# Expert weights on two DMA queues: the down chunks issued by GpSimd, the gate and up chunks by the sync engine

**Profiler page.** The page is one execution under the profiler, slowest core; times in us unless marked ns, Lnnn a source line. Parts: engine busy times, 40 slices in busy tenths (PEclk is TensorE's granted clock), DMA queues, the critical chain, the costliest instruction groups (busy, mean ns, idle before and its releaser), DMA issues.

```text
span 1325.9 us, 17149 instructions
## 1 busy us (share of the span) xinstructions
PE 1257.9 (95%) x6471; PEld 549.1 (41%) x6472; DVE 486.9 (37%) x962; ACT 252.0 (19%) x440; POOL 44.1 (3%) x66
## 2 busy tenths in 40 slices
PE   5999999997999999999999999999899999999996
PEld 4665654653433343334333333333333333343332
DVE  2623544466323332324233422232233223342334
ACT  1131124462111111111111111111111111111112
POOL 2000003402000000000000000000000000000000
PEclk9989999997999999999999999999999999999998
DMA  9513126136999557995999999999999979999994
GB/s 324 201 64 128 64 80 214 48 123 254 427 428 428 225 245 299 429 411 204 426 427 430 428 429 430 428 428 430 428 430 428 427 303 371 430 427 429 430 429 182
DMA packets 43400, 436.31 MB, mean 329 GB/s; under 512 B 5717, under 2 KB 6861, under 8 KB 18806
## 3 DMA queue, kind: packets, MB, share of 16 engines
q1 hardware_dynamic: 39376, 429.41, 77.7%
q0 software_dynamic: 2080, 6.48, 1.5%
q10 hardware_dynamic: 1926, 0.18, 0.1%
HBM read 432.33 MB, written 3.72 MB: 329 GB/s over the span
## 4 chain that ended last, share of the span: by engine, by line
PE 67%; DMA 28%; DVE 2%; issue 1%; ACT 1%; ACTq 0%; SPq 0%; DVEq 0%
DMA ring<-in_w_gate_up_dram 28%; PE PS L1723 27%; PE PS L1758 11%; PE PS L1244 7%; PE PS L1253 5%; PE PS L1685 4%; PE PS L1657 3%; PE PS L1206 3%; PE PS L1255 1%; PE PS L1540 1%; PE PS L1514 1%; PE PS L1711 1%; PE PS L1395 1%; DMA gffn<-in_norm_ffn_g_dram 1%; PE PS L1381 1%
## 5 line engine op out<-in xcount | busy, mean ns | idle before, releaser
L1723 PE MATMUL PS<-ring,r 128*64 128x512 f32 x2304 | 522.8, 597 | 29.1 <-DMA ring<-in_w_gate_up_dram 28.9
L1723 PEld LDWEIGHTS PS<-ring,r 128*64 128x64 f32 x2304 | 158.2, 137 | 335.7 <-issue 271.5
L1758 PE MATMUL PS<-ring,r 128*64 128x512 f32 x1152 | 255.2, 595 | 0.3
L1118 DVE SCALAR_TENSOR_TENSOR r<-PS,gprev,r 128x512 f32<-128x512 f32 (+1 forms) x222 | 152.5, 741 | 117.5 <-PE PS L1685 117.5
L1758 PEld LDWEIGHTS PS<-ring,r 128*64 128x64 f32 x1152 | 82.3, 137 | 148.3 <-issue 148.3
L1185 DVE TENSOR_TENSOR yy<-PS,yy 128x512 fp32r<-128x512 f32 x36 | 24.9, 691 | 253.4 <-ACT yy L717 253.4
L708 ACT ACTIVATE r<-r 128x512 f32<-128x512 f32 x36 | 22.7, 629 | 488.5 <-DVE r L1171 488.5
L1171 DVE TENSOR_SCALAR r<-PS 128x512 f32<-128x512 f32 x36 | 24.9, 691 | 232.0 <-PE PS L1723 232.0
L1206 PE MATMUL PS<-ident,r 128*128 128x128 f32 (+5 forms) x490 | 81.5, 297 | 14.8 <-DMA gffn<-in_norm_ffn_g_dram 12.5
L1244 PE MATMUL PS<-r,ring 128*128 128x323 f32 x320 | 88.9, 435 | 0.2 <-DVE r L755 0.2
L1206 PEld LDWEIGHTS PS<-ident,r 128*128 128x128 f32 (+5 forms) x490 | 62.2, 184 | 40.0 <-issue 20.3
(11 more groups left out here) (295 smaller groups left out, 770.0 us busy)
## 6 DMA issues: line engine op xcount, KB each, us to landing
ring<-in_w_gate_up_dram SPq DMA_DIRECT2D x128, 2048.0 KB, 19.2
ring<-in_w_down_dram SPq DMA_DIRECT2D x64, 2048.0 KB, 19.0
ring<-in_w_in_dram SPq DMA_DIRECT2D x8, 2048.0 KB, 18.4
ring<-in_w_out_dram SPq DMA_DIRECT2D x3, 2048.0 KB, 7.7
r<-in_x_prompt_dram SPq DMA_DIRECT2D x2, 512.0 KB, 4.0
r<-in_x_prompt_dram POOLq DMA_DIRECT2D x2, 512.0 KB, 4.8
r<-bias_table_clipped SPq DMA_DIRECT2D x4, 256.0 KB, 7.2
out_dram<-r SPq DMA_DIRECT2D x2, 512.0 KB, 2.7
```

Of the source, the lines that this page charges most:

```text
L1118: v.scalar_tensor_tensor(xx, PS[0:rows, out_banks(t)[h], :], gprev[0:rows, t:t + 1], xx, ALU.mult, ALU.add)\
L1723: last = mm(PS[64 * h:64 * h + 64, m, :], xt[:, k % 4, k // 4, :], w[:, kk, D * m + 512 * h:D * m + 512 * h + 512], start=False, stop=(k = ...
L1758: last = mm(PS[64 * h:64 * h + 64, 2, :], at[:, kk, c, :], w[:, kk, 512 * h:512 * h + 512], start=(c == 0 and kk == 0), stop=(c == 1 and k ...
```

**Timings so far.**

| what | before |
|---|---|
| time, median of 3 | 1328.42 us |
| profiled execution, its span | 1327.67 us, 1325.9 us |
| TensorE busy | 1257.9 us (95%) |
| gate and up products (L1723), busy | 522.8 us, 2304 matmuls |
| TensorE idle ahead of them, for `w_gate_up` | 28.9 us |
| down products (L1758), busy | 255.2 us, 1152 matmuls; idle ahead of them 0.3 us |
| sync engine's queue q1 | 429.41 MB |
| GpSimd's queue q0 | 6.48 MB |
| chain that ended last | PE 67%, DMA 28% |

**Task.**

```python
logits = (xt @ w_router + b_router).astype(jnp.float32)
top_val, top_idx = lax.top_k(logits, TOP_K)          # 4 of 32
gates = jax.nn.softmax(top_val, axis=-1)
...
def expert_block(args):
    xb, e = args
    gu = xb @ w_gate_up[e] + b_gate_up[e]            # 1024 -> 2048
    gate = jnp.minimum(gu[:, :D_FF], SWIGLU_LIMIT)
    up = jnp.clip(gu[:, D_FF:], -SWIGLU_LIMIT, SWIGLU_LIMIT)
    act = (up + 1) * gate * jax.nn.sigmoid(gate * SWIGLU_ALPHA)
    return act @ w_down[e] + b_down[e]               # 1024 -> 1024
```

**Patch.** The two down chunks of each expert leave the sync engine's list and are issued by GpSimd, on its queue, with a semaphore of their own for each chunk. The waits for the slots are the same as before, and so are the slots, the sizes and the layout. For the first expert both wait for the output projection (`OUT_PARTS`). TensorE waits on the new semaphores ahead of the down products.

```diff
+        d_full = [sem(f"d_full{c}") for c in range(DN_CHUNKS)]
...
             def load_expert(e, c):
-                if c < GU_CHUNKS:
-                    w, h, k0, k = w_gate_up[0], c // 2, 2 * (c % 2), 2
-                else:
-                    w, h, k0, k = w_down[0], c - GU_CHUNKS, 0, 4
-                rows = w[bass.ds(e, 1)].rearrange("a (h p k) n -> p (a h) k n", h=2, p=128)
-                load(EXPERT_SLOT[c], k, rows[:, h, k0:k0 + k, :])
-
-            for c in range(GU_CHUNKS + DN_CHUNKS):
+                rows = w_gate_up[0][bass.ds(e, 1)].rearrange("a (h p k) n -> p (a h) k n", h=2, p=128)
+                load(EXPERT_SLOT[c], 2, rows[:, c // 2, 2 * (c % 2):2 * (c % 2) + 2, :])
+
+            for c in range(GU_CHUNKS):
...
-            used = ["gs_used", "gs_used1", "gs_used2", "gu_mm", "ds_used", "d_mm"]
+            used = ["gs_used", "gs_used1", "gs_used2", "gu_mm"]
             with sp.Fori(1, NE) as e:
                 first = sp.value_load(before[0:1, bass.ds(e, 1)], min_val=1, max_val=MAX_BLOCKS)
-                for c in range(GU_CHUNKS + DN_CHUNKS):
+                for c in range(GU_CHUNKS):
...
+            def load_down(e, c):
+                rows = w_down[0][bass.ds(e, 1)].rearrange("a (h p k) n -> p (a h) k n", h=2, p=128)
+                pool.dma_start(ring[:, EXPERT_SLOT[GU_CHUNKS + c], :].rearrange("p (k n) -> p k n", k=4), rows[:, c, :, :])\
+                    .then_inc(d_full[c], 16)
+
+            pool.wait_ge(s["out_mm"], OUT_PARTS)
+            for c in range(DN_CHUNKS):
+                load_down(0, c)
             pool.wait_ge(s["ktv_out"], 6 * 16)
             pool.wait_ge(s["gates_held"], 1)
             pool.dma_start(gfin, norm_final_g.rearrange("(a n) -> a n", a=1).to_broadcast([128, D])).then_inc(s["gfin_in"], 16)
+            pool.wait_ge(s["route_ready"], 1)
+            with pool.Fori(1, NE) as e:
+                first = pool.value_load(before[0:1, bass.ds(e, 1)], min_val=1, max_val=MAX_BLOCKS)
+                for c in range(DN_CHUNKS):
+                    pool.wait_ge(s[("ds_used", "d_mm")[c]], first)
+                    load_down(e, c)
...
-                    pe.wait_ge(w_full[EXPERT_SLOT[i]], expert_arrival(i) + 16 * e)
+                    pe.wait_ge(d_full[c], 16 * (e + 1))
```

More of the change, by code:

```diff
@@ L291, in load_expert @@
             def load_expert(e, c):
-                if c < GU_CHUNKS:
-                    w, h, k0, k = w_gate_up[0], c // 2, 2 * (c % 2), 2
-                else:
-                    w, h, k0, k = w_down[0], c - GU_CHUNKS, 0, 4
-                rows = w[bass.ds(e, 1)].rearrange("a (h p k) n -> p (a h) k n", h=2, p=128)
-                load(EXPERT_SLOT[c], k, rows[:, h, k0:k0 + k, :])
-            for c in range(GU_CHUNKS + DN_CHUNKS):
+                rows = w_gate_up[0][bass.ds(e, 1)].rearrange("a (h p k) n -> p (a h) k n", h=2, p=128)
+                load(EXPERT_SLOT[c], 2, rows[:, c // 2, 2 * (c % 2):2 * (c % 2) + 2, :])
+            for c in range(GU_CHUNKS):
                 slot = EXPERT_SLOT[c]
-                wait_used(max(range(slot, FRONT, FRONT_SLOTS)) if slot < FRONT_SLOTS else N_IN)
+                wait_used(max(range(slot, FRONT, FRONT_SLOTS)))
                 load_expert(0, c)
```

**Outcome.** Change in run time: +2.1%.

The change made the kernel slower: 1353.76 us (median of 4 runs, 1349.90 to 1362.03) against 1327.62 us for the kernel before beside it (1325.38 to 1329.94), a ratio of 1.0212 with a 95% interval of 1.0188 to 1.0235. The profiled execution took 1355.87 us, its span 1354.2 us, 28.3 us more than the profiled span of before.

A forecast was written before the change was run, and what follows sets the result against it. The prediction took the DMA engines to bound the kernel in long runs of one-block experts. Losses of 8 us, 8 us and 0 to 4 us summed to some 17 us over 1328.4, giving 1345 us, range 1327 to 1360.

The forecast's parts named there:

- the order of arrival: In full stretches, down chunks take about half the engines and land early; the fourth gate chunk lands up to 9.8 us later.
- The step: A load on GpSimd's queue does not wait behind the sync engine's: 512 KB landed after 8.9 us, sync chunks took 18.4.
- No gain of bandwidth: In long runs of one-block experts the engines are full at 428 GB/s, so a second queue finds no free engine time.
- The prediction's other side: Two queues keep the engines fuller, shortening the 28.9 us of gate-chunk waits by a third: 1319 us; chance of faster 0.11.
- The loss at the end of the long run: At 1050 us, the same late fourth gate chunk as in the last block was to cost 8 us more.
- The loss at the end of the kernel: In the last block, 11.4 us of work stands behind what lands last, at about 1306 instead of 1296.7; taken as 8 us.
- that of the two short runs: The two short runs before the long one reach this point barely if at all: 0 to 4 us.
- the point: The predicted time of the whole kernel after the change, 1345 us, with a chance of 0.75 for slower.

**Why the prediction was right, and which terms were off.**

An expert's weights are six chunks of 2 MB: four gate and up chunks, then two down chunks. Where experts are loaded one behind the other the DMA engines are full or come to be; such a run ends where a block uses an expert that is already there. Of the 36 blocks, two short runs end at blocks 5 and 11, a long one at block 28 and the last one at block 36; a single expert loaded between the two short runs added nothing.

**The main cause, as predicted, is the order of arrival.** Two queues share the DMA engines, and a chunk that is needed later takes half of them from chunks that are needed sooner. The kernel went from 1327.62 to 1353.76 us. After the change the two queues had 53.9% and 52.0% of the engines while both had work, the down chunks landed in 14.3 us instead of 19.0, and all of TensorE's 41.1 us of waits for expert chunks stood ahead of the fourth gate and up chunk. With all six chunks put on GpSimd's queue, so that one queue again delivered them in the order of use, the kernel took 1327.03 us, 1.0005 (0.9984 to 1.0025) of the kernel before: GpSimd as the issuer costs nothing here that can be told from the noise; it is the split that costs. With two gate and up chunks on GpSimd in place of the two down chunks, the same split with another chunk overtaken, it took 1339.05 us, 12.6 us lost in place of 26.1, and the waits moved to the down products. With the second down chunk alone on GpSimd's queue it took 1339.75 us. No run split the chunks over two queues of the kind that the profile calls hardware_dynamic, so whether a second queue that is not GpSimd's would take the same share stays open.

The prediction read this sharing from a 512 KB load of GpSimd's that landed in 8.9 us beside 2 MB chunks of the sync engine's that took 18.4 us. By itself that was thin: at half of 428 GB/s 512 KB would take about 2.4 us (an estimate), and the sizes differ by four. The step came out right; that row did not show it.

The Trainium skill, "DMA: Bandwidth & Descriptors", section "Queues, rings and completion order", says that each DMA engine takes its queues in turn, a packet from one and then from the next. The trace agrees, roughly, by 53.9% and 52.0% of the engines for the two queues: a later chunk on one queue did not wait for an earlier one on the other.

**No gain of bandwidth, as predicted.** The prediction's other side was that two queues would keep the engines fuller. They were full already: 428 GB/s from 700 to 1050 us before and after.

**The loss at the end of the long run, predicted as 8 us, was 10.0 us.** The reason given, that the work from the fourth gate and up chunk to the second down chunk now stands behind the last byte, is what the trace shows. (The prediction put this end at 1050 us; in the trace it is the block whose down products started at 1085.14 us before.) Before, the engines delivered for about 7 us more behind that chunk; after, their share is 0.07 and then 0.00 while TensorE does the rest of the block. The size is in part luck: 8 us was set without a working, and the delay swings by 2 to 4 us between neighbouring waits of the long run; one block earlier the same term stood at 5.65 us. What the term left out is the clock: after the 4.03 us wait the granted clock was 0.50, TensorE's lower level of 1.2 GHz, in the following 3.7 us, the fourth chunk's first eight matmuls took 3.68 us instead of 1.94, and that block took 33.71 us (from the start of one block's down products to the next, 1073.65 to 1107.36), 2.95 us more than the usual 26.73 us and its wait.

**The loss at the end of the kernel, predicted as 8 us, was 6.1 us.** The prediction placed it in the last block, as a wait for the fourth gate and up chunk. The last wait, 2.81 us, is in the block before, and in the last block that chunk came just in time: the engines' share fell to 0.35 from 1326 to 1327 us and the chunk was taken at 1327.59. What was predicted of the last byte holds all the same: before, the engines went on until TensorE was at the down products; after, they were done more than 5 us ahead of them. The long waits come in about every second block; that a block that starts late gives the next chunks time to land would explain it, but no run shows it.

**The term that failed is that of the two short runs, taken as 0 to 4 us: 6.85 and 2.75 us, 9.6 together.** The prediction held, without a working, that these runs reach the point at which the DMA engines hold TensorE up barely if at all. With four experts loaded in a row, and with three, they reached it: there were waits of 1.42 and 3.66 us in the fourth and fifth block and 2.52 us at the end of the second run, and the fifth block took 1.55 us more than its normal time and its wait. With this the sum of the four places is 25.7 us (6.85 + 2.75 + 10.00 + 6.10) where 17 were forecast. The remaining 2.6 us of the profiled difference, 28.3 us, lie ahead of the first down chunk's issue; the medians differ by 26.1 us. The time stayed inside the range, 8.8 us above the point.

**The prediction had no term for TensorE's clock, and how much of the loss it is can be read from the traces only in part.** On TensorE, 12.05 of the 25.7 us are more idle time and 13.65 us the same matmuls taking longer, with a mean granted clock of 0.98 where it was 1.00. Not all of the 13.65 us need be a loss of their own: while the DMA engines are what holds the kernel up, a faster TensorE would presumably only wait longer. At the three places where a run ended behind a wait of 2.8 us or more, the block took 1.55, 2.95 and 1.84 us longer than its normal time and its wait together, 6.3 us. Some 0.2 us of each belongs to the wait itself, since the block with the wait of 1.42 us, behind which the matmuls kept their normal time, was longer by 0.21 us in the same way. That leaves about 5.7 us of the 25.7 as an estimate of what the clock cost by itself. No run took the clock's fall away and left the late chunks, so its share is not shown.

**What to carry to other kernels.**

A stream of transfers that are used in a fixed order, over DMA engines that are already full, did best on one queue here: a second one added no bandwidth (428 GB/s either way) and let later transfers take about half of the engines from the next one needed. Look at which transfer lands last in each stretch and how much work stands behind it, since that work is what is lost where a full stretch ends (here at four places, for 25.7 us, with the slower clock in it). The sum of TensorE's waits is a poor measure of it: it was 28.9 us before, 41.1 us after the change, and only 29.5 us with two gate and up chunks on GpSimd's queue, which still lost 12.6 us. Which engine issues is a separate question: 186 chunks of 2 MB from GpSimd on one queue ran in the time of the sync engine.

**What was not expected of the hardware.**

- Behind the waits of up to 1.26 us for expert chunks in the kernel before, the next matmuls kept their normal time, and its granted clock from 700 to 1050 us was 1.00. After the change, behind waits of 2.8 to 4.9 us, eight matmuls took 2.62 to 3.68 us instead of 1.94, with a granted clock of 0.50 (1.2 GHz) from 744.95 to 748.60. So 27 short waits, 28.9 us together, left the clock at its upper level (2.4 GHz), and 14 waits of 41.1 us, nine of them of 2.8 us or more, did not. With the second down chunk alone on GpSimd, some waits of 2.4 us had slower matmuls behind them (3.57 us for the eight behind 2.43 us) and others not (1.94 us behind 2.47 us).
- The two halves are not exact: from 740.10 to 744.95, with the fourth gate and up chunk awaited, GpSimd's queue had 61.0% of the engines and the sync engine's 40.5%, where they were 53.9% and 52.0% from 410 to 412.
- A 2 MB load issued by GpSimd kept that engine 0.53 us and landed in 19.6 to 19.9 us in a full stretch with all six chunks on its queue; from the sync engine it was 19.0 to 19.2 us.
